# The sample's rows in the down projection: 32 columns of float32 weights, four matmuls on the four quarters of a bank

## The chip, the cores and the metric

The kernel runs on one core of one Trainium2 chip. The metric is the device time of one execution in microseconds (us). The clock of TensorE that the profile calls granted is 1.00 at 2.4 GHz and 0.50 at 1.2 GHz.

## What is computed

One step of a one-layer encoder: a norm, a combined projection, window attention and a gated mixing side by side, an output projection, then a feed-forward part, with a final norm. There are 1024 rows of a prompt and 32 rows of a running stream, called the sample. All is float32. The part that matters:

```
def swiglu(h, w_gate, w_up, w_down):
    return (jax.nn.silu(h @ w_gate) * (h @ w_up)) @ w_down

yp = yp + swiglu(rms_norm(yp, g_ffn[l]), w_gate[l], w_up[l], w_down[l])   # 1024 rows
ys = ys + swiglu(rms_norm(ys, g_ffn[l]), w_gate[l], w_up[l], w_down[l])   # 32 rows, the sample
```

D_MODEL is 1024, D_FF 2816: w_down is 2816 x 1024, and its product with the hidden rows is the down projection.

## The kernel before

A float32 factor of the large products is split in two float32r parts, a rounded one (hi, a cast on ScalarE) and the remainder (lo, a subtraction on VectorE, `low`). A product is three matmuls, hi*hi, hi*lo and lo*hi (`three_passes`, lines 1004 to 1006). The prompt's feed-forward products are further cut to seven products of half-size blocks (Strassen's way).

The down projection is the last large part. It runs in 8 stages, n = 0 to 7. A stage takes one form of the weights (a quarter of w_down, 11 pairs of 128 rows by 512 columns, or a sum of quarters) and one form of the hidden rows, each fetched in six groups (`GROUP_PAIRS`: 2, 2, 2, 2, 2 and 1 pairs). For each group SyncE issues the transfer (`load_w`, `load_x`) to one of three landing places, ScalarE casts (`form_hi`, lines 1663 and 1677), VectorE makes the remainder (`form_lo`, line 1749, a helper's), and TensorE multiplies. There are rings of 8 places for weights (`w_dn`) and rows (`x_dn`); a cast into a place waits until TensorE has finished the group that was there (`group_done`). A stage is four tiles of 128 rows by 512 columns (`down_tile`, t = 0 to 3), 33 matmuls each, summed in one bank of PSUM per tile.

The sample takes no part in the seven products. Its 32 rows go through the four plain quarters of w_down, in stages 0, 1, 4 and 5 (`PLAIN_OF`, `down_sample`, lines 1319 to 1344), with the same weight places: in stages 0, 1 and 4 ahead of the last tile, and stage 5 is the sample alone. The sample's rows, hi and lo side by side, are the stationary operand with 64 columns (`sample_act`), and two matmuls per pair run over the weights' hi and lo part. The result is 64 partitions of a bank: 0 to 31 from the rows' hi part, 32 to 63 from the lo part. Stages 0 and 1 sum the left 512 output columns in bank 0, stages 4 and 5 the right ones in bank 7 (`SAMPLE_BANKS`).

`sample_act` is made from `sample_in` by `sample_act_hi` (ScalarE, line 1685) and `sample_act_lo` (VectorE, line 2178), for the even half ahead of stage 0's work and for the odd half at its end.

VectorE adds both parts to the sample's row sums (`add_sample`, line 2202): half 0 in stage 1, after the remainders of groups 0 to 3 of stage 2, and half 1 in stage 5, after the remainders for stage 6. The second addition waits for the first. TensorE waits for half 0 (`sample_added` 1) before the first tile of stage 2, which takes bank 0 again, and for half 1 (`sample_added` 2) before the fourth tile of stage 6, which takes bank 7.

Every engine works in the order in which its instructions are written.

Three other places of the kernel, in attention and mixing, multiply float32 operands with no split: `mix` (line 1106, 128 columns), `scores` (lines 1126 to 1138; 1126 and 1127 are the sample's, with 32 columns of weights) and `probs_v` (line 1176, 64 columns of weights; the first head's result goes to partitions 0 to 63 of the bank, the second's to 64 to 127).

Of the kernel before, what the change touches and what calls it, by code (L numbers as in the profile page):

```python
# [11 lines left out]
P = 128  # L12
# [53 lines left out]
SAMPLE_BANKS = [DOWN_B[0], DOWN_B[3]]  # L66
PIECES = 4
# [151 lines left out]
def build(nc, a, o):  # L219
# [3 lines left out]
    with ExitStack() as ctx:  # L223
# [3 lines left out]
        def sem(name):  # L227
            return ctx.enter_context(nc.semaphore(name))
# [67 lines left out]
        def place(name, shape, at, dt=F32):  # L296
# [36 lines left out]
        sample_act = [place("sample_act_even", [P, CHUNKS, 2, DEC], h_at + 60928, F32R),  # L333
                      place("sample_act_odd", [P, CHUNKS, 2, DEC], h_at + 63744, F32R)]
# [129 lines left out]
        sample_hi = sem("sample_hi")  # L464
        sample_lo = sem("sample_lo")
# [531 lines left out]
        def _(pe):  # L997
# [323 lines left out]
            def down_sample(n):  # L1321
# [7 lines left out]
                if n in (0, 1):  # L1329
                    pe.wait_ge(sample_lo, odd + 1)  # L1330
                for g, pairs in enumerate(GROUP_PAIRS):
                    k = GROUPS_A_FORM * n + g
                    pe.wait_ge(w_dn_lo, k + 1)
                    for c in range(pairs):
                        both = sample_act[odd][:, GROUP * g + c, :, :].rearrange("p h t -> p (h t)")
                        out = ps[0:2 * DEC, SAMPLE_BANKS[h], :]
                        w = [w_dn[k % RING][:, v, c, :] for v in range(2)]
                        end = not first and g == GROUPS_A_FORM - 1 and c == pairs - 1
                        mm(out, both, w[0], start=first and g == 0 and c == 0, stop=False)  # L1339
                        last = mm(out, both, w[1], start=False, stop=end)  # L1340
# [16 lines left out]
        def _(act):  # L1357
# [327 lines left out]
            def sample_act_hi(x):  # L1685
                act.wait_ge(sample_landed[x], 16)
                act.wait_ge(product_done, product_count(STEPS - 1, P3, 1))
                nc.scalar.copy(sample_act[x][:, :, 0, :], sample_in[x][:, :, :]).then_inc(sample_hi, 1)

# [26 lines left out]
            sample_act_hi(0)  # L1716
            for n in range(STAGES - 1):
                copies = n in (0, 1, 3)
                if n != 5:
# [14 lines left out]
                    if n == 0:  # L1734
                        sample_act_hi(1)
# [11 lines left out]
        def _(dve):  # L1747
# [430 lines left out]
            def sample_act_lo(x):  # L2178
                dve.wait_ge(sample_hi, x + 1)
                low(sample_act[x][:, :, 1, :], sample_in[x][:, :, :], sample_act[x][:, :, 0, :]).then_inc(sample_lo, 1)  # L2180

# [20 lines left out]
            def add_sample(h):  # L2202
# [7 lines left out]
                nc.vector.tensor_tensor(y, ps[DEC:2 * DEC, SAMPLE_BANKS[h], :], y, ALU.add).then_inc(low_added, 1)  # L2210
                dve.wait_ge(low_added, h + 2)
# [16 lines left out]
            for n in range(STAGES):  # L2228
# [30 lines left out]
                if n == 0:  # L2259
                    sample_act_lo(1)  # L2260
# [30 lines left out]
```

## Time and profile before

| | |
|---|---|
| median of 3 executions | 1084.46 us (1083.86, 1084.46, 1087.53) |
| the profiled execution | 1087.48 us, of which the span of the instructions is 1085.6 us |
| busy share of the span: TensorE, VectorE, ScalarE, GpSimd | 95%, 59%, 37%, 36% |
| down projection, from its first wait to its last tile | about 822 to 1078 us |
| mean granted clock of TensorE | 0.984 |

PE is TensorE's matmul, PEld its weight load (which overlaps it), DVE VectorE, ACT ScalarE, POOL GpSimd, SP SyncE. Times are from the start of the span. The page gives each engine's busy time and the chain of work that ended last, in shares of the span. The duration of a matmul in the trace holds the time that it takes to run through the array: successive matmuls overlap, and their distance is read from start to start. The idle time in brackets is that just before the instruction, and the name behind the arrow is what ended it. In the views by windows a stretch has each engine's busy time, its number of instructions, the granted clock and what the transfers moved.

### The profile page before, as it was taken

The numbers are of one execution on the slowest core, as the hardware profiler recorded it, in microseconds if no ns is written. First come the engines' busy times: TensorE is split into PE (matmuls) and PEld (weight loads), VectorE is DVE, ScalarE is ACT, GpSimd is POOL, SyncE is SP. The second block draws the span as 40 slices with busy tenths as digits, with TensorE's granted clock in tenths as the row PEclk, the third lists the DMA queues.
The fourth block names the chain that finished last, engine by engine and source line by source line (L and its number), as shares of the span: only waits on it lengthen the run. The fifth ranks groups of instructions, "written<-read, shape, count | busy, mean of one in ns | idle before, by whom it ended". The sixth has DMA issues, their size and how long they took to land.

```text
span 1085.6 us, 19541 instructions
## 1 busy us (share of the span) xinstructions
PE 1033.4 (95%) x7160; PEld 948.9 (87%) x7160; DVE 638.5 (59%) x947; ACT 396.3 (37%) x771; POOL 388.0 (36%) x445
## 2 busy tenths in 40 slices
PE   5999999999999799999999999999997999999697
PEld 4999998888886699999999999999996777877485
DVE  5376547655544767657657656666747326552654
ACT  5412244444322433333333333333324423431551
POOL 2011100000001348658658668667653002020245
PEclk9999999999999799999999999999998999999899
DMA  8311332002224335454454464364356846642844
GB/s 274 97 32 41 94 67 60 21 1 85 91 98 121 90 92 158 128 163 142 130 174 136 121 190 136 115 188 144 107 165 250 294 164 213 206 138 92 306 140 160
DMA packets 171778, 147.19 MB, mean 136 GB/s; under 512 B 22096, under 2 KB 143504, under 8 KB 171728
## 3 DMA queue, kind: packets, MB, share of 16 engines
q1 hardware_dynamic: 171728, 146.51, 43.2%
q8 instruction: 33, 0.54, 0.2%
q14 instruction: 17, 0.14, 0.0%
HBM read 105.52 MB, written 41.06 MB: 135 GB/s over the span
## 4 chain that ended last, share of the span: by engine, by line
PE 89%; DVE 5%; DMA 3%; ACT 1%; issue 1%; SPq 0%; POOL 0%; POOLq 0%; ACTq 0%; DVEq 0%
PE ps L1004 27%; PE ps L1005 27%; PE ps L1006 27%; DMA xd_in<-act_scratch 2%; PE ps L1041 1%; DVE w_dn L1749 1%; DVE x_dn L1749 1%; DMA wd_in<-t_scratch 1%; PE ps L1176 1%; PE ps L1154 1%; PE ps L1106 1%; PE ps L1339 1%; PE ps L1340 1%; PE ps L1138 1%; DVE x_forms L1749 1%
## 5 line engine op out<-in xcount | busy, mean ns | idle before, releaser
L1004 PE MATMUL ps<-x_forms,w_forms 128*128 128x256 f32 (+1 forms) x1232 | 354.6, 288 | 9.9 <-DVE w_forms L1749 6.8
L1005 PE MATMUL ps<-x_forms,w_forms 128*128 128x256 f32 (+1 forms) x1232 | 355.3, 288 | 0.0
L1006 PE MATMUL ps<-x_forms,w_forms 128*128 128x256 f32 (+1 forms) x1232 | 354.1, 287 | 0.0
L1004 PEld LDWEIGHTS ps<-x_forms,w_forms 128*128 128x128 f32 x1232 | 236.8, 192 | 10.7 <-issue 6.1
L1006 PEld LDWEIGHTS ps<-x_forms,w_forms 128*128 128x128 f32 x1232 | 236.4, 192 | 0.0
L1005 PEld LDWEIGHTS ps<-x_forms,w_forms 128*128 128x128 f32 x1232 | 236.2, 192 | 0.0
L1004 PE MATMUL ps<-w_dn,x_dn 128*128 128x512 f32 x308 | 123.0, 399 | 20.6 <-issue 9.9
L1005 PE MATMUL ps<-w_dn,x_dn 128*128 128x512 f32 x308 | 122.1, 396 | 0.0
L1006 PE MATMUL ps<-w_dn,x_dn 128*128 128x512 f32 x308 | 121.7, 395 | 0.0
L1749 DVE TENSOR_TENSOR w_forms<-w_sums,w_forms 128x512 fp32r<-128x512 f32 x88 | 74.1, 843 | 68.2 <-ACT w_forms L1547 67.7
L1749 DVE TENSOR_TENSOR w_dn<-wd_in,w_dn 128x1024 fp32r<-128x1024 f32 (+1 forms) x48 | 61.1, 1277 | 78.4 <-ACT w_dn L1663 77.8
L1547 ACT CAST w_forms<-w_sums 128x512 fp32r<-128x512 f32 x88 | 54.4, 621 | 130.8 <-PE ps L1006 130.8
L857 POOL TENSOR_SCALAR meansq<-sumsq 128x1 f32<-128x1 f32 (+1 forms) x27 | 9.8, 365 | 257.4 <-ACT xn_ffn L1387 226.0
L1004 PEld LDWEIGHTS ps<-w_dn,x_dn 128*128 128x128 f32 x308 | 59.1, 192 | 36.3 <-issue 21.8
L1663 ACT CAST w_dn<-wd_in 128x1024 fp32r<-128x1024 f32 (+1 forms) x48 | 46.9, 977 | 89.9 <-PE ps L1006 61.0
L1006 PEld LDWEIGHTS ps<-w_dn,x_dn 128*128 128x128 f32 x308 | 59.1, 192 | 12.7
L1005 PEld LDWEIGHTS ps<-w_dn,x_dn 128*128 128x128 f32 x308 | 59.2, 192 | 12.1
L1749 DVE TENSOR_TENSOR x_dn<-xd_in,x_dn 128x1024 fp32r<-128x1024 f32 (+1 forms) x42 | 53.9, 1285 | 4.8 <-ACT x_dn L1677 4.5
L971 POOL TENSOR_TENSOR y_acc_even<-resid,down_u 128x512 f32<-128x512 f32 x4 | 7.0, 1745 | 118.5 <-DVE down_u L2188 75.5
L1749 DVE TENSOR_TENSOR w_forms<-w_stage_even,w_forms 128x512 fp32r<-128x512 f32 x33 | 34.3, 1040 | 25.2 <-ACT w_forms L1547 25.2
L2065 DVE TENSOR_TENSOR ffn_q<-ffn_q 128x256 f32<-128x256 f32 (+1 forms) x44 | 24.2, 550 | 36.9 <-ACT ffn_q L1566 36.9
L1677 ACT CAST x_dn<-xd_in 128x1024 fp32r<-128x1024 f32 (+1 forms) x42 | 41.0, 978 | 11.5 <-DMA xd_in<-act_scratch 11.5
(242 smaller groups left out, 2076.9 us busy)
## 6 DMA issues: line engine op xcount, KB each, us to landing
xd_in<-act_scratch SPq DMA_DIRECT2D x35, 512.0 KB, 5.8
t_raw<-in_w_down SPq DMA_DIRECT2D x88, 128.0 KB, 2.6
act_scratch<-act_sums SPq DMA_DIRECT2D x22, 512.0 KB, 3.8
wd_in<-in_w_down SPq DMA_DIRECT2D x20, 512.0 KB, 6.3
wd_in<-t_scratch SPq DMA_DIRECT2D x20, 512.0 KB, 4.7
stage<-in_w_in SPq DMA_DIRECT2D x28, 256.0 KB, 3.6
w_stage_even<-in_w_gate SPq DMA_DIRECT2D x22, 256.0 KB, 3.3
w_stage_even<-in_w_up SPq DMA_DIRECT2D x22, 256.0 KB, 4.5
```

The source lines that it names most:

```text
L1004: mm(out, wh, xh, start=first, stop=False, skip_group_check=onto)
L1005: mm(out, wh, xl, start=False, stop=False, skip_group_check=onto)
L1006: return mm(out, wl, xh, start=False, stop=last, skip_group_check=onto)
L1041: t = turn(out[:, k, 0:n], src[:, P * k:P * k + P], ident[rows, rows])
L1106: t = mm(out[:, P * x:P * x + n], vn[0:n, g % 2, i, :], wsp_t[0:n, g, 0:n], start=True, stop=True)
L1138: last = mm(out[DH:P, at:at + P], cat[hp, j, odd:odd + DH], k_t[hp, even:even + P], start=True, stop=True)
L1154: t = turn(ps[:, 6, at:at + P], probs[:, u % 3, 2 * h + x, :], ident[:, :])
L1547: nc.scalar.copy(wf[:, n, 0, :, :], src).then_inc(w_form_hi, 1)
L1663: nc.scalar.copy(w_dn[k % RING][:, 0, 0:pairs, :], wd_in[k % STAGED_FORMS][:, 0:pairs, :]).then_inc(w_dn_hi, 1)
L1677: nc.scalar.copy(x_dn[k % RING][:, 0, 0:pairs, :], xd_in[k % STAGED_FORMS][:, 0:pairs, :]).then_inc(x_dn_hi, 1)
L1749: return nc.vector.tensor_tensor(out, x, hi.bitcast(F32), ALU.subtract)
L2065: nc.vector.tensor_tensor(pq[:, j, 0, 0:w], pq[:, j, 0, 0:w], pq[:, j, 1, 0:w], ALU.add).then_inc(q_ready, 1)
```

## The change

The sample's rows stay float32 as they are fetched: `sample_act` and the two steps that made it are gone. A matmul takes 32 columns of `sample_in` as weights and runs over the hi part or the lo part of w_down, read as float32. Each of the 22 matmuls of a stage writes 32 partitions of the bank; its place m counts on through both stages of a half, and m % 4 chooses the quarter (`QUARTERS`). So four sums of 32 rows stand in a bank at the end, and `add_sample` adds them one after another, in four steps where there were two. TensorE waits for the landing of `sample_in` where it waited for `sample_lo`.

```diff
--- before.py
+++ after.py
@@ -64,6 +64,11 @@
 STAGED_FORMS = 3
 DOWN_A, DOWN_B = [3, 5, 2, 4], [0, 1, 6, 7]
 SAMPLE_BANKS = [DOWN_B[0], DOWN_B[3]]
+
+
+
+QUARTERS = [slice(DEC * x, DEC * x + DEC) for x in range(4)]
+SAMPLE_MATMULS = 4 * CHUNKS
 PIECES = 4
 LAST_ORDER = [0, 2, 4, 6, 8, 1, 3, 5, 7]
 
@@ -330,8 +335,6 @@
         xd_in = [place(f"xd_in_{x}", [P, GROUP, 512], work_at + y) for x, y in enumerate((24576, 28672, 20480))]
         sample_in = [place("sample_in_even", [P, CHUNKS, DEC], h_at + 8192),
                      place("sample_in_odd", [P, CHUNKS, DEC], h_at + 43008)]
-        sample_act = [place("sample_act_even", [P, CHUNKS, 2, DEC], h_at + 60928, F32R),
-                      place("sample_act_odd", [P, CHUNKS, 2, DEC], h_at + 63744, F32R)]
         y_even = place("y_acc_even", [P, TILES, D], work_at + 40960)
         y_odd = place("y_acc_odd", [P, TILES, D], work_at)
         y_sample = place("y_acc_sample", [DEC, D], work_at + 57344)
@@ -461,8 +464,6 @@
         wd_in_landed = [sem(f"wd_in_landed{x}") for x in range(STAGED_FORMS)]
         xd_in_landed = [sem(f"xd_in_landed{x}") for x in range(STAGED_FORMS)]
         sample_landed = [sem(f"sample_landed{x}") for x in range(2)]
-        sample_hi = sem("sample_hi")
-        sample_lo = sem("sample_lo")
         sample_back = sem("sample_back")
         resid_landed = [sem(f"resid_landed{x}") for x in range(2)]
         resid_used = sem("resid_used")
@@ -1327,17 +1328,17 @@
                 if n == 4:
                     pe.wait_ge(u2_down, TILES)
                 if n in (0, 1):
-                    pe.wait_ge(sample_lo, odd + 1)
+                    pe.wait_ge(sample_landed[odd], 16)
+                m = 0 if first else SAMPLE_MATMULS // 2
                 for g, pairs in enumerate(GROUP_PAIRS):
                     k = GROUPS_A_FORM * n + g
                     pe.wait_ge(w_dn_lo, k + 1)
                     for c in range(pairs):
-                        both = sample_act[odd][:, GROUP * g + c, :, :].rearrange("p h t -> p (h t)")
-                        out = ps[0:2 * DEC, SAMPLE_BANKS[h], :]
-                        w = [w_dn[k % RING][:, v, c, :] for v in range(2)]
-                        end = not first and g == GROUPS_A_FORM - 1 and c == pairs - 1
-                        mm(out, both, w[0], start=first and g == 0 and c == 0, stop=False)
-                        last = mm(out, both, w[1], start=False, stop=end)
+                        for v in range(2):
+                            last = mm(ps[QUARTERS[m % 4], SAMPLE_BANKS[h], :], sample_in[odd][:, GROUP * g + c, :],
+                                      w_dn[k % RING][:, v, c, :].bitcast(F32),
+                                      start=m < 4, stop=m >= SAMPLE_MATMULS - 4)
+                            m += 1
                     if n == 5:
                         last.then_inc(group_done, 1)
                 if n == 1:
@@ -1682,11 +1683,6 @@
                 if n != 5:
                     act_hi(GROUPS_A_FORM * PRODUCT_STAGE.index(n) + g)
 
-            def sample_act_hi(x):
-                act.wait_ge(sample_landed[x], 16)
-                act.wait_ge(product_done, product_count(STEPS - 1, P3, 1))
-                nc.scalar.copy(sample_act[x][:, :, 0, :], sample_in[x][:, :, :]).then_inc(sample_hi, 1)
-
             def copy_out(n, t):
 
                 dst, copied = {0: (du[:, t, :], u_copied), 1: (y_even[:, t, 0:512], c11_ready),
@@ -1713,7 +1709,6 @@
             silu_c12(last, 1, 1)
             form_hi(0, 4)
             form_hi(0, 5)
-            sample_act_hi(0)
             for n in range(STAGES - 1):
                 copies = n in (0, 1, 3)
                 if n != 5:
@@ -1731,8 +1726,6 @@
                         copy_out(n, TILES - 1)
                     form_hi(n + 1, 4)
                     form_hi(n + 1, 5)
-                    if n == 0:
-                        sample_act_hi(1)
                     if n == 4:
                         for g in range(GROUPS_A_FORM):
                             act_hi(GROUPS_A_FORM * PRODUCT_STAGE.index(6) + g)
@@ -2175,10 +2168,6 @@
                 if n != 5:
                     act_lo(GROUPS_A_FORM * PRODUCT_STAGE.index(n) + g)
 
-            def sample_act_lo(x):
-                dve.wait_ge(sample_hi, x + 1)
-                low(sample_act[x][:, :, 1, :], sample_in[x][:, :, :], sample_act[x][:, :, 0, :]).then_inc(sample_lo, 1)
-
             def add_tile(n, t):
 
                 a, b = ps[:, DOWN_A[t], :], ps[:, DOWN_B[t], :]
@@ -2207,9 +2196,10 @@
                     dve.wait_ge(sample_back, 16)
                 else:
                     dve.wait_ge(group_done, groups_with(5, GROUPS_A_FORM - 1))
-                nc.vector.tensor_tensor(y, ps[DEC:2 * DEC, SAMPLE_BANKS[h], :], y, ALU.add).then_inc(low_added, 1)
-                dve.wait_ge(low_added, h + 2)
-                nc.vector.tensor_tensor(y, ps[0:DEC, SAMPLE_BANKS[h], :], y, ALU.add).then_inc(sample_added, 1)
+                for x in range(3):
+                    nc.vector.tensor_tensor(y, ps[QUARTERS[x], SAMPLE_BANKS[h], :], y, ALU.add).then_inc(low_added, 1)
+                    dve.wait_ge(low_added, 3 * h + x + 2)
+                nc.vector.tensor_tensor(y, ps[QUARTERS[3], SAMPLE_BANKS[h], :], y, ALU.add).then_inc(sample_added, 1)
 
             last = STEPS - 1
             second_u(last, 0)
@@ -2224,7 +2214,6 @@
             hidden(last, 1, 1)
             form_lo(0, 4)
             form_lo(0, 5)
-            sample_act_lo(0)
             for n in range(STAGES):
                 added = n in (2, 4, 6, 7)
                 if n == 5:
@@ -2256,8 +2245,6 @@
                 if n < STAGES - 1:
                     form_lo(n + 1, 4)
                     form_lo(n + 1, 5)
-                if n == 0:
-                    sample_act_lo(1)
                 if n == 4:
                     for g in range(GROUPS_A_FORM):
                         act_lo(GROUPS_A_FORM * PRODUCT_STAGE.index(6) + g)
```

## Rows read from the trace of the kernel before

**Rows 1.** The page: busy time of engines, share of the span, instructions.
```profile
PE 1033.4 (95%) x7160; PEld 948.9 (87%) x7160; DVE 638.5 (59%) x947; ACT 396.3 (37%) x771; POOL 388.0 (36%) x445
```

**Rows 2.** The page: the chain that ended last, shares by engine.
```profile
PE 89%; DVE 5%; DMA 3%; ACT 1%; issue 1%; SPq 0%; POOL 0%; POOLq 0%; ACTq 0%; DVEq 0%
```

**Rows 3.** Windows: length, busy us of PE PEld DVE ACT POOL, PEclk, DMA, GB/s.
```profile
853.00:859.00 6.00, 6.00 (x28) 3.72 (x27) 3.41 (x3) 3.06 (x4) 0.00 (x0) 1.00 1.05 385
...
1000.00:1005.40 5.40, 5.40 (x24) 2.91 (x22) 4.21 (x5) 2.78 (x4) 0.00 (x0) 1.00 0.72 266
1005.40:1015.30 9.90, 0.01 (x2) 0.04 (x1) 6.17 (x6) 5.38 (x6) 0.00 (x0) 0.73 0.83 291
```

**Rows 4.** Timeline of TensorE, 850 to 862 us: start, duration, instruction.
```profile
852.92 0.39 PE L1006 MATMUL ps<-w_dn,x_dn 128*128 128x512 f32 x1
853.14 0.40 PE L1339 MATMUL ps<-w_dn,sample_act_even 128*64 128x512 f32 x1
...
858.21 0.40 PE L1004 MATMUL ps<-w_dn,x_dn 128*128 128x512 f32 x1
```

**Rows 5.** Timeline of TensorE, 75.9 to 77.6 us: float32, 128 columns.
```profile
75.88 1.95 PE L1106 MATMUL ps<-wsp_t,work 128*128 128x128 f32 x16
```

**Rows 6.** Timeline of TensorE, 160.6 to 162.9 us: float32 on array parts.
```profile
160.73 0.29 PE L1005 MATMUL ps<-h_late,wbuf 128*128 128x288 f32 x1
160.87 0.29 PE L1006 MATMUL ps<-h_late,wbuf 128*128 128x288 f32 x1
161.09 0.26 PE L1126 MATMUL ps<-work 64*32 64x32 f32 x4
161.18 0.29 PE L1127 MATMUL ps<-work 64*32 64x64 f32 x4
...
161.98 0.73 PE L1176 MATMUL ps<-work 128*64 128x64 f32 x16
162.64 0.40 PE L1004 MATMUL ps<-h_late,wbuf 128*128 128x288 f32 x1
162.88 0.30 PE L1005 MATMUL ps<-h_late,wbuf 128*128 128x288 f32 x1
```

**Rows 7.** Timeline of ScalarE, 985 to 1030 us: a cast.
```profile
994.31 1.05 ACT L1663 CAST w_dn<-wd_in 128x1024 fp32r<-128x1024 f32 x1 [23.64 <-PE ps L1006]
```

**Rows 8.** Timeline of VectorE, 893 to 903.5 us.
```profile
895.92 1.23 DVE L1749 TENSOR_TENSOR w_dn<-wd_in,w_dn 128x1024 fp32r<-128x1024 f32 x1 [16.34 <-ACT w_dn L1663]
...
900.58 0.68 DVE L2210 TENSOR_TENSOR y_acc_sample<-ps,y_acc_sample 32x512 f32<-32x512 f32 x1
901.30 0.68 DVE L2212 TENSOR_TENSOR y_acc_sample<-ps,y_acc_sample 32x512 f32<-32x512 f32 x1
902.47 1.23 DVE L1749 TENSOR_TENSOR w_dn<-wd_in,w_dn 128x1024 fp32r<-128x1024 f32 x1 [0.49 <-ACT w_dn L1663]
```

**Rows 9.** Timeline of TensorE, 900 to 902.8 us: the start of stage 2.
```profile
902.04 0.50 PE L1004 MATMUL ps<-w_dn,x_dn 128*128 128x512 f32 x1 [1.17 <-DVE y_acc_sample L2212]
```

**Rows 10.** Timeline of VectorE, 1022 to 1042 us: second half.
```profile
1024.01 0.68 DVE L2210 TENSOR_TENSOR y_acc_sample<-ps,y_acc_sample 32x512 f32<-32x512 f32 x1
```

**Rows 11.** Tile sample_act_even (min/median/max ns, starts); TensorE at 833 us.
```profile
L1688 ACT CAST sample_act_even<-sample_in_even x1: 480/480/480, 831.3 to 831.3; 128x352 fp32r<-128x352 f32 x1
L1749 DVE TENSOR_TENSOR sample_act_even<-sample_in_even,sample_act_even x1: 1047/1047/1047, 835.2 to 835.2; 128x352 fp32r<-128x352 f32 x1
...
833.12 0.77 PE L1004 MATMUL ps<-w_dn,x_dn 128*128 128x512 f32 x1 [4.86 <-DVE x_dn L1749]
```

**Rows 12.** Pauses of TensorE in its timeline, and windows at half clock.
```profile
971.86 0.47 PE L1004 MATMUL ps<-w_dn,x_dn 128*128 128x512 f32 x1 [1.74 <-DVE x_dn L1749]
...
351.37 0.55 PE L1004 MATMUL ps<-x_forms,w_forms 128*128 128x256 f32 x1 [2.33 <-DVE w_forms L1749]
...
351.20:354.60 3.40, 2.90 (x12) 0.50 0.05 13
371.70:378.50 6.80, 5.67 (x25) 0.50 0.26 75
```

## The prediction, made before the changed kernel was run

> **What bounds the kernel now.** The page first: 1085.6 us of span, TensorE busy for 95% of it, VectorE for 59%, ScalarE for 37% [rows 1]; the chain that ended last is 89% TensorE and 5% VectorE [rows 2]. So two things cost time here: time added to TensorE's stream where nothing waits behind it, and work added to another engine while TensorE stands waiting for it. The windows by stage sort the four places where the sample's rows run in the down projection (stages 0, 1, 4 and 5): from 853 to 859 us TensorE is busy throughout at the full clock, in 1000 to 1005.4 us as well, but then it stands still until 1015.3 us [rows 3]. Then the timelines: TensorE around one sample block, VectorE around the first addition of the sample's sums.
>
> **The sample block as it is.** One block is 22 matmuls of 64 columns of weights by 512; the first starts at 853.14 and the first of the next tile at 858.21, so it takes 5.06 us, 0.230 each [rows 4]. There are four of them, starting near 853, 888, 988 and 1000 us. Durations overlap (390 ns each); only the distance of starts counts. Entering it costs nothing that can be seen: from the last full-width start at 852.92 it is 0.22 us, the usual distance.
>
> **The same block in float32.** 22 matmuls again. A float32 matmul leaves two records here: the block of mixing matmuls shows 16 records for 8 matmuls of 128 columns, in 1.95 us with the last one's 0.275, so (1.95 - 0.275)/15 = 0.112 us a record, 0.87 ns a column [rows 5]. The float32r matmul of 512 columns takes 0.2275, 0.44 ns a column. So float32 costs, per record, twice, and per matmul four times as much. At 512 columns a record is about 0.432 us (128 columns take 0.112, 64 take 0.058 by the next row; 0.83 ns a column and 5 ns fixed), a matmul 0.863.
>
> What it gets back depends on whether matmuls on different quarters run side by side. The probs-times-v matmuls (line 1176: 8 matmuls, 16 records, 64 columns each, half of them to the upper 64 partitions of the bank and half to the lower) are the nearest case: 16 records in 0.73 us with 0.222 for the last, so 0.51 us from first start to last, 0.034 a record [rows 6]. One after another they would need 15 x 0.056 = 0.84. So two column halves do run at once, at the full rate of each, though they are not issued alternately. I take the same for four quarters. Six of the 22 matmuls fall to the fullest quarter: 12 x 0.432 = 5.18 us.
>
> Then the seams. On leaving the tiled block at line 1176 the next full-width matmul starts at 162.64, while the last tiled record started at 161.98 + 0.51 = 162.49 and needs 0.06: a drain of 0.09; and that matmul's successor comes 0.24 later instead of 0.13, so its weight load lies open, 0.11. Going in: 0.22 us from the last full-width start at 160.87 to the first at line 1126, instead of 0.13, again 0.09 [rows 6]; the first load of 32 columns I put at 0.03 (below the 0.11 of a 128-column one). Together 0.32. **Block after: 5.50 us, 0.44 more.** The bounds of this term: 5.18 - 5.06 = +0.12 with no seams at all; 22 x 0.863 + 0.32 = 19.3 us with no overlap, +14.2.
>
> Which blocks count? Those of stages 0 and 1 lie ahead of the last tile of their stage; in TensorE's timeline no wait lies between the one that ends at 833.12 [rows 11] and the one that ends at 902.04 [rows 9]. Stage 4's lies ahead of the tile whose finished groups release the casts of the next weights, so all that follows moves with it. Stage 5's is followed by 9.9 us of standing still [rows 3], set by a chain of casts and transfers that begins at 994.31 us with the release of a buffer by stage 4's last tile [rows 7]; the stage-5 block may grow by nearly 10 us before anything sees it. So 3 x 0.44 = **+1.3 us**, with 0.44 more hidden.
>
> **The additions.** Each half of the sample's result is now added in four steps instead of two. VectorE's timeline at the end of stage 1: remainders from 895.92 on, then the two additions at 900.58 and 901.30, 0.72 apart (the second waits for the first) [rows 8]; TensorE stands still until 902.04, which the timeline puts down to the second addition [rows 9]. Two more steps on exactly this path: **+1.44 us**. Behind them on VectorE queues the remainder at 902.47 (which waited 0.49 for ScalarE, so it is pushed by 0.95 only) and TensorE, itself 1.44 later, needs it not before its fifth group, 5.5 us into the stage. The other half's additions, at 1024.01, release only TensorE's fourth tile of stage 6 (three tiles of 33 matmuls, 7.5 us each, behind 1015.3, so some 14 us later) [rows 10]: nothing.
>
> **What goes.** The sample's rows are no longer split: one cast of 0.48 us and one subtraction of 1.05 for the even half, and the same pair for the odd half near 870 us. They start at 831.3 and 835.2 us; TensorE's stall before stage 0's last groups ended at 833.12, on a remainder queued ahead of that subtraction [rows 11], and it waits for nothing from there until 900 us. Worth nothing; if the stall before them had been theirs, 1.05.
>
> **The clock.** The pause at 902.04 has 1.17 us of idle time by the timeline and grows to 2.61. Does TensorE keep its 2.4 GHz through it? The one that ends at 971.86, with 1.74 us idle, kept it; the one that ends at 351.37, 2.33 us after some light transposing, did not: from 351.2 on the granted clock is 0.50, 1.2 GHz, for 3.4 us [rows 12]. 2.61 is beyond the one that lost it. 3.4 us at half rate lose about 1.6 us; elsewhere it was 6.8 us at half rate, 3.4 lost. I take **+1.6 us**, as a little likelier than not; the bounds are 0 and 3.4.
>
> **Sum.** 1.3 + 1.44 + 1.6 = +4.3 us on the profiled execution's 1087.48 (span 1085.6), so 1091.8. The three runs shown have their median at 1084.46, 3.0 us lower; the sum carries over, 1088.8. A measurement of this kernel tells apart about 0.3%, 3.25 us: below 1081.2 is faster, above 1087.7 slower.
>
> **The rivals.**
> *The clock holds.* The other terms alone, +2.8: 1087.2, within the 0.3%. For it: the pause of 1.74 us kept the clock, and the one of 2.33 had transposes, not dense matmuls, ahead of it.
> *Four quarters don't run four abreast.* The trace shows two at a time, never four, and four float32 streams of 512 columns read twice the data per us of what the float32r stream reads. At two abreast a block takes 11 x 0.863 + 0.32 = 9.8 us, +4.8; three blocks 14.3, with additions and clock +17.4: 1101.8. One at a time: +14.2 x 3, the stage-5 block sticking out by 4.3, +50: 1134. Something between four and two, say 6.4 us a block, gives +4.0 + 3.0 = +7: 1091.5. It decides as soon as a record's distance on one quarter exceeds 0.43.
> The Trainium skill (TensorE: Matmul & The Clock Gate, "Measured speedup vs the span model") gives 2.38 times for three column tiles of 32 by 512, which speaks against the full four; as an estimate, at 2.38/3 of the ideal rate a block takes 5.18/0.79 + 0.32 = 6.9 us, and the sum would be +8.5.
> The same skill (TensorEngine Tiling (Array Packing), "Key Properties") says that a change of tiling mode drains the engine; the 0.09 us going in and out agree [rows 6].
> *The other side: faster.* One mechanism: a matmul with only 32 columns of float32 weights needs one pass a column, not two per record. A record of 512 columns then takes 0.23, the block 12 x 0.23 + 0.32 = 3.1, a gain of 2.0 in each of three, and with the additions and the clock the whole -2.9: 1081.5; with the clock kept 1080.0. It decides from a record below 0.35 us (block 4.5, three gains of 0.5, which outweigh the additions). Against it: line 1126 and 1127 have weights of 32 columns, and 8 records of 32 and 64 columns, two row halves abreast, fill 161.09 to 161.25 at the ordinary 0.03 and 0.06 each [rows 6].
> *Nothing comes of it.* The additions are absorbed because VectorE gets to them sooner: then +1.3 and no change of the clock, 1085.8. Against it: VectorE is at work without a break from 895.92, on groups released by TensorE itself.
>
> **How the numbers follow.** Forecast with clock loss 0.40; clock holds 0.26; quarters at part speed or less 0.22; additions absorbed 0.08; faster mechanism 0.04. Likeliest: 1088.8, its own range 1087.5 to 1091. The range of 8 in 10 leaves out the fast case and the two-abreast and serial cases (some 0.12), and takes in 1085.8 and the partly abreast ones: 1085.2 to 1097. Above 0.3%: 0.38 of the forecast, 0.21 of the part-speed case, and 0.05 of the case with the clock held, which stands 0.5 below the line: 0.64. Faster by as much: most of its one mechanism, 0.03. Same: the rest, 0.33.
>
> **What the profile after would show.** Two records per sample matmul, 44 per block, with four starting within some 0.1 us and the next four 0.43 later; the block from first start to the next tile's first 5.5 us. Four additions 0.72 apart from about 901.5 us on, and TensorE's pause there 3.0 us start to start. The granted clock at 0.50 from some 904 us for 3.4 us, or not. The pause after stage 5 shorter by 0.4, with the same end relative to stage 4. Wrong if the records on a quarter stand more than 0.45 apart, if a seam costs several tenths more, or if the pause at stage 2 doesn't grow by 1.4.

## The result and the profile after

| | before | changed |
|---|---|---|
| median of 20 executions | 1085.25 us | 1087.88 us |
| lowest and highest | 1082.01, 1087.59 | 1085.58, 1091.09 |
| ratio, 95% interval | | 1.003 (1.0019 to 1.004) |
| profiled execution, span | 1087.48, 1085.6 us | 1087.68, 1085.9 us |

The changed kernel is slower by 2.6 us in the medians, 3.3 by the ratio, 2.1 to 4.3 by its interval: the kind of change that was forecast (+4.3), at about two thirds of it. Whether it is over the 0.3% that the prediction took as the line can't be said: by the medians it is 0.24%, by the ratio 0.30%.

The two profiled executions differ by only 0.2 us, which says little. In the one of the changed kernel the last full-width matmul before the first sample block starts at 850.23 us, in that of the kernel before at 852.92 [rows 4], ahead of anything that was changed: earlier pauses and clock losses fell out differently. So spans aren't compared here, but stretches. From that matmul to the end of the span it is 232.7 us before and 235.7 after, +3.0.

This +3.0 is one execution of each kernel. Both were profiled once more later (experiments 11 and 12): there the same stretch is 232.2 and 238.1 us. Most of the added 2.5 us of the second changed profile is the pause after stage 5, 11.82 us in place of 9.97. So a single stretch settles nothing to the microsecond; the terms below are read place by place.

Timeline of TensorE in the changed kernel around the first sample block (start, duration, instruction, count; the 44 records of the block are merged):

```profile
850.23 0.39 PE L1007 MATMUL ps<-w_dn,x_dn 128*128 128x512 f32 x1
850.55 5.34 PE L1338 MATMUL ps<-w_dn,sample_in_even 128*32 128x512 f32 x44
855.82 0.50 PE L1005 MATMUL ps<-w_dn,x_dn 128*128 128x512 f32 x1
856.16 0.40 PE L1006 MATMUL ps<-w_dn,x_dn 128*128 128x512 f32 x1
```

44 records in 5.34 us, with 0.59 for the last one's own duration. The next tile starts 5.59 us after the last full-width matmul, where [rows 4] have 5.29; its second matmul comes 0.34 later and not 0.23, the open weight load. So a block takes 5.59 - 0.23 + 0.11 = 5.47 us, 0.41 more than before.

The same timeline in shorter windows, up to 850.75 and up to 851.3 us, shows the first four records and then the first eight (they end 0.42 us apart):

```profile
850.55 0.64 PE L1338 MATMUL ps<-w_dn,sample_in_even 128*32 128x512 f32 x4
850.55 1.06 PE L1338 MATMUL ps<-w_dn,sample_in_even 128*32 128x512 f32 x8
```

One record lasts 0.59 us, so four of them in 0.64 have started within 0.05: four quarters side by side.

The last full-width matmuls ahead of the second block, before and then changed, check the 0.41 over a whole stage:

```profile
887.92 0.39 PE L1006 MATMUL ps<-w_dn,x_dn 128*128 128x512 f32 x1
...
885.69 0.39 PE L1007 MATMUL ps<-w_dn,x_dn 128*128 128x512 f32 x1
```

From 852.92 to 887.92 it is 35.00 us, from 850.23 to 885.69 it is 35.46: +0.46 a block. The missing 0.05 lies in the next few full-width matmuls, which still start some hundredths further apart. Three blocks are 1.2 to 1.4 us.

The line of the sample's matmuls in the changed kernel, both halves (count, least/median/most ns, first and last start), and the timeline of VectorE and TensorE at the start of stage 2:

```profile
L1338 PE MATMUL ps<-w_dn,sample_in_even x88: 592/592/617, 850.5 to 1005.3; 128*32 128x512 f32 x88
L1338 PE MATMUL ps<-w_dn,sample_in_odd x88: 592/592/617, 886.0 to 992.3; 128*32 128x512 f32 x88
...
897.54 1.22 DVE L1742 TENSOR_TENSOR x_dn<-xd_in,x_dn 128x1024 fp32r<-128x1024 f32 x1
898.68 2.11 DVE L2200 TENSOR_TENSOR y_acc_sample<-ps,y_acc_sample 32x512 f32<-32x512 f32 x3
900.82 0.69 DVE L2202 TENSOR_TENSOR y_acc_sample<-ps,y_acc_sample 32x512 f32<-32x512 f32 x1
901.44 1.20 DVE L1742 TENSOR_TENSOR w_dn<-wd_in,w_dn 128x1024 fp32r<-128x1024 f32 x1
...
898.71 0.39 PE L1007 MATMUL ps<-w_dn,x_dn 128*128 128x512 f32 x1
901.56 0.79 PE L1005 MATMUL ps<-w_dn,x_dn 128*128 128x512 f32 x1 [2.47 <-DVE y_acc_sample L2202]
902.16 0.63 PE L1006 MATMUL ps<-w_dn,x_dn 128*128 128x512 f32 x1
902.58 0.63 PE L1007 MATMUL ps<-w_dn,x_dn 128*128 128x512 f32 x1
...
971.70 0.47 PE L1005 MATMUL ps<-w_dn,x_dn 128*128 128x512 f32 x1 [1.74 <-DVE x_dn L1742]
```

Four additions behind the same remainder, and TensorE idle for 2.47 us where [rows 9] have 1.17: +1.30. After it the matmuls stand 0.43 apart and last 0.63: the clock is at half. (The last line, a wait at stage 4, is needed under experiment 3.) The windows of the changed kernel (length, busy us of PE PEld DVE ACT POOL, granted clock, DMA share, GB/s) show the clock there, the block and the pause after stage 5:

```profile
850.00:856.00 6.00, 6.00 (x48) 1.80 (x47) 3.40 (x3) 3.06 (x4) 0.00 (x0) 1.00 1.04 383
1005.40:1015.90 10.50, 0.53 (x5) 0.05 (x1) 6.21 (x7) 5.38 (x6) 0.00 (x0) 0.74 0.83 272
...
901.20:904.60 3.40, 3.04 (x7) 2.46 (x8) 3.40 (x5) 3.40 (x5) 0.00 (x0) 0.50 0.61 191
904.60:908.00 3.40, 3.40 (x16) 2.79 (x16) 0.38 (x1) 1.06 (x2) 0.00 (x0) 1.00 0.91 240
```

7 matmuls in 3.4 us at half clock, 16 in the next 3.4. TensorE stood idle for the first 0.36 us of the slow window, so less than half of 3.4 is lost; experiment 3 gives 1.4 us.

### The profile page after: what moved, and what is told of

Its sections match the earlier page's. It is cut to its first block, busy times and chain, and to the rows that moved or that the text cites. A ratio compares the mean times of both kernels' runs of the same rounds, so it can differ in the third digit from the quotient of the medians.

```text
span 1085.9 us, 19715 instructions
## 1 busy us (share of the span) xinstructions
PE 1033.1 (95%) x7248; PEld 940.8 (87%) x7248; DVE 640.0 (59%) x949; ACT 395.4 (36%) x769; POOL 389.7 (36%) x445
## 4 chain that ended last, share of the span: by engine, by line
PE 88%; DVE 6%; DMA 2%; issue 2%; ACT 1%; POOL 0%; SPq 0%; POOLq 0%; ACTq 0%; DVEq 0%
PE ps L1005 27%; PE ps L1006 26%; PE ps L1007 26%; PE ps L1338 2%; PE ps L1042 1%; DMA xd_in<-act_scratch 1%; PE ps L1177 1%; PE ps L1155 1%; DMA out_state_gmlp_v_sample<-work 1%; DVE x_dn L1742 1%; PE ps L1139 1%; DVE w_dn L1742 1%; DVE work L1827 1%; DVE ln_st L1821 1%; DMA gain<-in_g_mix 0%
```

## The experiments

The theory to test: the difference is made of three blocks at 0.41 us, two additions in TensorE's pause at stage 2 (1.3 us), and the clock behind that pause. All ratios are to the kernel before, with 95% intervals. It ran anew beside each set of experiments, and the ratios are taken within a set: its median was 1085.39 us beside experiments 1 to 4, 1085.11 beside 5 to 8 and 1086.08 beside 9 and 10. Experiments 6 and 7 were executed twice each, 8 six times, 9 seven times, the others twelve times.

**1. Two of the four additions left out (changed kernel).**

```diff
-                for x in range(3):
-                    nc.vector.tensor_tensor(y, ps[QUARTERS[x], SAMPLE_BANKS[h], :], y, ALU.add).then_inc(low_added, 1)
-                    dve.wait_ge(low_added, 3 * h + x + 2)
-                nc.vector.tensor_tensor(y, ps[QUARTERS[3], SAMPLE_BANKS[h], :], y, ALU.add).then_inc(sample_added, 1)
+                nc.vector.tensor_tensor(y, ps[DEC:2 * DEC, SAMPLE_BANKS[h], :], y, ALU.add).then_inc(low_added, 1)
+                dve.wait_ge(low_added, h + 2)
+                nc.vector.tensor_tensor(y, ps[0:DEC, SAMPLE_BANKS[h], :], y, ALU.add).then_inc(sample_added, 1)
```

> The changed kernel with two of the four additions per half left out: quarters 2 and 3 of the bank are not added, so the sample's rows are incomplete. Theory (a block costs 0.41 us more, the additions 1.3 us more through TensorE's pause at stage 2, the longer pause sometimes costs the clock): TensorE's idle time before stage 2 falls back from 2.5 to about 1.2 us, the granted clock stays 1.00 there, and what is left over the kernel before is 3 blocks x 0.41 = 1.2 us, ratio 1.0011. Rival A (the float32 blocks carry all of the difference, the additions are covered): the pause stays as it is and the ratio at 1.003.

Measured: 1.0007 (0.9995 to 1.002), median 1085.79 us. TensorE's timeline at stage 2 in this kernel:

```profile
899.28 0.39 PE L1007 MATMUL ps<-w_dn,x_dn 128*128 128x512 f32 x1
900.81 0.50 PE L1005 MATMUL ps<-w_dn,x_dn 128*128 128x512 f32 x1 [1.14 <-DVE y_acc_sample L2201]
901.15 0.40 PE L1006 MATMUL ps<-w_dn,x_dn 128*128 128x512 f32 x1
```

The pause is back at its old length and the clock stays. Rival A's unchanged pause is refuted by this; the time fits the theory's 1.0011 and excludes 1.003. Its interval holds 1 as well: the blocks' 1.2 to 1.4 us are too small for these times, and rest on the timelines and on experiments 6 and 7.

**2. Four additions in the kernel before.**

```diff
-                nc.vector.tensor_tensor(y, ps[DEC:2 * DEC, SAMPLE_BANKS[h], :], y, ALU.add).then_inc(low_added, 1)
-                dve.wait_ge(low_added, h + 2)
+                for x, q in enumerate((1, 1, 0)):
+                    nc.vector.tensor_tensor(y, ps[DEC * q:DEC * q + DEC, SAMPLE_BANKS[h], :], y, ALU.add).then_inc(low_added, 1)
+                    dve.wait_ge(low_added, 3 * h + x + 2)
```

> The kernel before with four additions per half in place of two: each of the two partition ranges is added twice, so the sample's rows are wrong; the matmuls are as before. Theory: the pause at stage 2 grows by 1.3 to 1.4 us, to 2.5 us idle; +1.3 us, and up to 1.7 more in executions in which the clock is lost behind it: ratio 1.0012 to 1.0028. Rival A: within 0.0005 of 1. The second half's additions show in neither case.

Measured: 1.0024 (1.0011 to 1.0036), 2.6 us. Its timeline and the window behind the pause:

```profile
901.56 0.50 PE L1004 MATMUL ps<-w_dn,x_dn 128*128 128x512 f32 x1 [2.59 <-DVE y_acc_sample L2213]
...
902.20:905.60 3.40, 3.40 (x10) 0.50 0.57 183
```

The additions alone, with old matmuls, make most of the difference: 2.59 - 1.17 = 1.42 us of pause, and the clock behind it. Rival A, within 0.0005 of 1, is excluded.

**3. The pause filled with nine matmuls (changed kernel).**

```diff
+                    pe.wait_ge(c12_ready, 2 * STEPS - 1 + t // 2)
                     if t == 0:
+                        k = GROUPS_A_FORM * n
+                        pe.wait_ge(w_dn_lo, k + 1)
+                        pe.wait_ge(x_dn_lo, k + 1)
+                        for _ in range(9):
+                            mm(ps[:, DOWN_B[1], :], x_dn[k % RING][:, 0, 0, 0:P], w_dn[k % RING][:, 0, 0, :],
+                               start=True, stop=True)
                         pe.wait_ge(sample_added, 1)
-                    pe.wait_ge(c12_ready, 2 * STEPS - 1 + t // 2)
```

> The changed kernel with 9 matmuls of 128 x 512 on stage 2's own first group, written to a bank that the second tile starts anew, before TensorE waits for the additions: 2.05 us of work in a pause of 2.5 us. Theory: no path is longer, the clock stays at 1.00 after the pause, and the time is that of the changed kernel less what the clock costs on average (0.5 to 1.6 us): +2.5 us on the kernel before without any of it, ratio 1.0023. Rival B (the clock falls as often in both kernels and costs nothing more in the changed one): the same as the changed kernel, 1.003, or more if the extra matmuls delay the tile.

Measured: 1.0016 (1.0003 to 1.003), median 1086.53 us. The windows at stage 2 show the full clock with 2.97 and 3.40 us of work in them; then TensorE's first matmul of stage 2 and the one behind the wait at stage 4:

```profile
899.00:902.40 3.40, 2.97 (x13) 1.00 0.64 245
902.40:905.80 3.40, 3.40 (x16) 1.00 0.82 252
...
900.50 0.50 PE L1005 MATMUL ps<-w_dn,x_dn 128*128 128x512 f32 x1 [0.43 <-DVE y_acc_sample L2208]
969.24 0.47 PE L1005 MATMUL ps<-w_dn,x_dn 128*128 128x512 f32 x1 [1.73 <-DVE x_dn L1748]
```

From one to the other it is 68.74 us; in the changed kernel, with the same wait at its end, it is 971.70 - 901.56 = 70.14. So the clock loss costs 1.4 us there. In experiment 2, against the kernel before and up to the first wait at stage 4 (68.03 and 66.45 us), it costs 1.6. By the times the direction is the theory's, 1.5 us less than the changed kernel by the ratios, but the two intervals overlap and this one reaches rival B's 1.003, so the average price of the clock isn't measured by this. What the profiles do show is that it is lost in some executions and not in others. Five profiled executions have the pause of 2.5 to 2.6 us idle: the changed kernel, its second profile (experiment 12) and experiment 2 lost it for 3.4 us, experiments 8 and 10 kept it. The windows behind the pause in experiment 12, then in 8 and in 10:

```profile
899.90:903.30 3.40, 3.00 (x7) 0.50 0.63 202
...
900.40:903.80 3.40, 3.15 (x14) 1.00 0.58 183
...
902.00:905.40 3.40, 3.07 (x13) 1.00 0.63 216
```

Once 1.6 and twice 1.4 us in five is 0.9 on average, an estimate from five executions. The pause of 1.1 to 1.2 us, which was there before, lost it in none of the four profiles that have it (the kernel before twice, experiments 1 and 6).

**4 and 5. The first half summed in bank 7 (changed kernel, and kernel before).** TensorE then waits for its additions before the fourth tile of stage 2, and VectorE adds after all remainders of the stage.

```diff
-SAMPLE_BANKS = [DOWN_B[0], DOWN_B[3]]
+SAMPLE_BANKS = [DOWN_B[3], DOWN_B[3]]
...
                 elif p == P6:
-                    if t == 0:
+                    if t == TILES - 1:
                         pe.wait_ge(sample_added, 1)
...
-                if n == 1:
-                    add_sample(0)
                 if added:
                     add_tile(n, TILES - 1)
                 if n < STAGES - 1:
                     form_lo(n + 1, 4)
                     form_lo(n + 1, 5)
+                if n == 1:
+                    add_sample(0)
```

> The changed kernel with the sample's first half summed in bank 7 too: TensorE waits for its additions before the fourth tile of stage 2 and not the first, and VectorE adds after the remainders of stage 2. Theory: the pause at stage 2 goes, all of it (2.5 us idle, with the clock loss behind it), the four additions cost nothing; against the kernel before +1.2 us of blocks less its own pause of 1.17 us: ratio 1.000. Rival A: 1.002, since only the small pause that was there before is saved. Rival C (VectorE's remainders for stage 2, not the additions, release it at nearly the same time): a pause of over 1 us stays and the time is that of the changed kernel, 1.003.

> The kernel before with the sample's first half in bank 7 as well, TensorE waiting for its two additions before the fourth tile of stage 2, VectorE adding after the remainders of stage 2. Theory: its pause of 1.17 us at stage 2 goes and nothing else changes; it is faster than the changed kernel with the same edit by the blocks, 1.2 us: ratio 0.9989, or lower by as much as the same edit gave in the changed kernel beyond its price. Rival C (the remainders set the start of stage 2 as well): part of the pause stays and the ratio is above 0.9995.

Measured: 0.9987 (0.9977 to 0.9997) for the changed kernel with it, 0.9986 (0.9976 to 0.9996) for the kernel before with it; medians 1084.07 and 1084.16 us. In both, TensorE's waits from 880 to 960 us are empty: the pause at stage 2 is wholly the additions', and rivals A and C fall. Two things came out other than expected. Experiment 4 was to be at 1.000 and is below it, by 0.0003 to 0.0023. And 1.2 us of blocks should lie between the two kernels, which came out alike (the intervals allow it). What the two profiles differ in besides is the first of the two waits at stage 4, below: experiment 5 has it (0.70 us idle), experiment 4 has not. That can be a part of both; that it is so in the medians isn't shown.

**6 and 7. Two quarters, and one quarter (changed kernel).** The quarter is chosen by m % 2, with two additions; then always the first, with one.

```diff
-                            last = mm(ps[QUARTERS[m % 4], SAMPLE_BANKS[h], :], sample_in[odd][:, GROUP * g + c, :],
+                            last = mm(ps[QUARTERS[m % 2], SAMPLE_BANKS[h], :], sample_in[odd][:, GROUP * g + c, :],
                                       w_dn[k % RING][:, v, c, :].bitcast(F32),
-                                      start=m < 4, stop=m >= SAMPLE_MATMULS - 4)
+                                      start=m < 2, stop=m >= SAMPLE_MATMULS - 2)
```

> The changed kernel with only two quarters of the bank used (m % 2), and so two additions per half. Theory (a quarter's records stand 0.43 us apart whatever the others do): a block takes 11 x 0.863 + 0.3 = 9.8 us, 4.8 more than before, three of them on the path and the fourth in the pause behind stage 5: +14.2 us with the additions as before, 1099.5. Rival D (the four streams of the changed kernel are as fast as two can be, the shared part being the data read): a block of 5.5 us again, and the time of the two-additions kernel, +1.2.

> The changed kernel with one quarter of the bank used for all 22 matmuls of a block and one addition per half. Theory: a block takes 22 x 0.863 + 0.3 = 19.3 us, 14.2 more than before; three on the path make 42.7, stage 5's block sticks out of its pause by about 4.3, one addition less at stage 2 gives back 0.7: about +46 us, 1131. Rival D: records of one quarter can follow each other faster than 0.43, and a block takes under 15 us.

Measured: 1.0124 (1.0101 to 1.0147), median 1099.49 us, and 1.0382 (1.0358 to 1.0407), 1127.56. The blocks, with two quarters and then with one:

```profile
850.28 0.39 PE L1007 MATMUL ps<-w_dn,x_dn 128*128 128x512 f32 x1
850.60 9.64 PE L1338 MATMUL ps<-w_dn,sample_in_even 128*32 128x512 f32 x44
860.16 0.50 PE L1005 MATMUL ps<-w_dn,x_dn 128*128 128x512 f32 x1
...
850.34 0.39 PE L1007 MATMUL ps<-w_dn,x_dn 128*128 128x512 f32 x1
850.66 19.07 PE L1338 MATMUL ps<-w_dn,sample_in_even 128*32 128x512 f32 x44
869.66 0.50 PE L1005 MATMUL ps<-w_dn,x_dn 128*128 128x512 f32 x1
```

Reckoned as above, 9.76 and 19.2 us a block. Of the 44 records a quarter gets 44, 22 or at most 12, and from the first to the last of them, without the last one's 0.59 us, it is (19.07 - 0.59)/43, (9.64 - 0.59)/21 and (5.34 - 0.59)/11: 0.43 us each, whether one, two or four quarters are in use. Rival D falls. With one quarter the time came out some 4.5 us below the +46 that was expected, outside the interval. A part of that had been left out. The block of stage 5 now fills the pause after it whole, and with the pause the half clock behind it goes; from there to the end of the span it is 68.4 us in place of 70.3, 1.9 less:

```profile
1003.00:1032.00 29.00, 29.00 (x89) 12.80 (x88) 1.38 (x2) 0.00 (x0) 0.00 (x0) 1.00 0.04 14
1032.00:1060.00 28.00, 28.00 (x84) 11.90 (x83) 15.19 (x14) 13.16 (x14) 0.00 (x0) 1.00 0.59 197
```

And TensorE waits 0.31 us for the one addition in place of 1.17, 0.9 less where 0.7 was expected. 42.4 of three blocks, 4.2 of the fourth, less 1.9, less 0.9 gives 43.8, the difference of the two profiles from the first block to the end of the span (276.5 and 232.7), against 41.5 (38.8 to 44.2) measured. What is left, 2.3 us, is inside the interval of two executions and isn't explained.

**8. The split of the sample's rows put back (changed kernel).** Its result is read by nobody.

```diff
+            def sample_act_hi(x):
+                act.wait_ge(sample_landed[x], 16)
+                act.wait_ge(product_done, product_count(STEPS - 1, P3, 1))
+                nc.scalar.copy(sample_act[x][:, :, 0, :], sample_in[x][:, :, :]).then_inc(sample_hi, 1)
...
+            def sample_act_lo(x):
+                dve.wait_ge(sample_hi, x + 1)
+                low(sample_act[x][:, :, 1, :], sample_in[x][:, :, :], sample_act[x][:, :, 0, :]).then_inc(sample_lo, 1)
```

> The changed kernel with the cast on ScalarE and the subtraction on VectorE of the sample's rows put back at their old places; nobody reads their result. Theory: they start behind the last remainder that TensorE waits for, so TensorE's waits between 820 and 900 us stay as they are and the time is the changed kernel's, 1.003 of the kernel before. Rival E: their removal had given something back; the time then rises by up to 1 us over the changed kernel's, ratio 1.004.

Measured: 1.0032 (1.0017 to 1.0048). TensorE's waits ahead of stage 2 (line, total us, times, longest), here from 820 to 900 us and in the changed kernel from 818 to 896:

```profile
PE ps L1009 <- DVE x_dn L1754: 6.4, 2, 4.9
...
PE ps L1005 <- DVE x_dn L1742: 6.4, 2, 4.9
```

The waits are the same, as the theory has it. The time decides nothing between the theory and rival E: both 1.003 and 1.004 lie in the interval. So taking the split away is worth nothing that can be seen ahead of stage 2, and nothing over some 2 us in the whole; whether it bears on stage 4 is taken up next.

**9 to 12. The two waits at stage 4.** In the profile of the kernel before TensorE waits twice for a remainder at stage 4, 0.88 and 1.74 us; in that of the changed kernel once, 1.74. (The expectations below give the same waits as 1.04 and 1.91.) TensorE's waits from 955 to 975 us, before and after, and VectorE's and GpSimd's timelines there, before and then after:

```profile
PE ps L1004 <- DVE x_dn L1749: 2.6, 2, 1.7
PE ps L1005 <- DVE x_dn L1742: 1.7, 1, 1.7
...
963.78 2.34 DVE L1749 TENSOR_TENSOR w_dn<-wd_in,w_dn 128x1024 fp32r<-128x1024 f32 x1 [1.92 <-ACT w_dn L1663]
963.74 1.29 POOL L971 TENSOR_TENSOR y_acc_even<-resid,down_u 128x512 f32<-128x512 f32 x1 [43.05 <-DMA resid<-y_scratch]
...
964.71 1.23 DVE L1742 TENSOR_TENSOR w_dn<-wd_in,w_dn 128x1024 fp32r<-128x1024 f32 x1 [1.92 <-ACT w_dn L1664]
964.70 2.38 POOL L972 TENSOR_TENSOR y_acc_even<-resid,down_u 128x512 f32<-128x512 f32 x1 [43.08 <-DMA resid<-y_scratch]
```

VectorE's remainder and GpSimd's addition start within some hundredths of a microsecond of each other, and one of the two takes about double. Among the profiles so far the split seemed to sort them: both waits in the kernel before and in experiments 2, 5 and 8, which have the split, one in the changed kernel and in 1, 3, 4 and 6, which haven't. But experiment 7 has no split, and both waits, 0.86 and 1.74 us. VectorE and GpSimd there:

```profile
988.71 2.32 DVE L1742 TENSOR_TENSOR w_dn<-wd_in,w_dn 128x1024 fp32r<-128x1024 f32 x1 [1.92 <-ACT w_dn L1664]
988.65 1.30 POOL L972 TENSOR_TENSOR y_acc_even<-resid,down_u 128x512 f32<-128x512 f32 x1 [43.02 <-DMA resid<-y_scratch]
```

To test it: both kernels profiled once more with nothing edited, and two timed kernels in which the transfers of residual rows 2 and 3, whose landing starts GpSimd, are issued later:

```diff
                     load_w(GROUPS_A_FORM * n + g)
+                    if n == 5 and g == 2:
+                        load_resid(2)
+                        load_resid(3)
...
-                if n in (4, 6):
-                    for k in ((2, 3) if n == 4 else (4, 5)):
+                if n == 6:
+                    for k in (4, 5):
                         load_resid(k)
```

> The kernel before with two edits: the sample's first half in bank 7, and the transfers of residual rows 2 and 3 issued after the third weight transfer of stage 5 and no longer ahead of the first. In the kernel before, their landing starts GpSimd at 963.7 us, beside VectorE's last remainders for stage 4, which then take 2.3 and 1.8 us in place of 1.2 and 0.7, while TensorE stands for 1.04 and 1.91 us. Theory F (GpSimd's two additions beside them slow the remainders, and by that TensorE): the remainders keep 1.2 and 0.7 us, both waits go but for some tenths, 2.5 us; with the 1.2 to 1.5 us of the bank edit -3.9 us, ratio 0.9964. Rival G (the remainders are late by their own number, whatever GpSimd does): the waits stay, 0.9986.

> The changed kernel with the same later transfer of residual rows 2 and 3. Its profile shows one wait of 1.91 us there and not the one of 1.04, since VectorE's first remainder (1.22 us) got ahead of GpSimd. Theory F: that wait goes, 1.8 us less than the changed kernel, 1.0013 of the kernel before. If the changed kernel usually has both waits, as the kernel before, 2.6 less, 1.0006. Rival G: no change, 1.003.

> The kernel before, profiled once more, for the order of GpSimd's and VectorE's first instructions at the start of stage 4 and for the clock behind the pause at stage 2. If the removed split makes the difference at stage 4, this has both waits (1.04 and 1.91 us) again; if it is a race between a landing and VectorE's start, it may have either. The clock stays at 1.00 behind the pause of 1.2 us at stage 2.

> The changed kernel, profiled once more, for the same two places. If the removed split makes the difference at stage 4, this has the one wait of 1.9 us only; if it is a race, it may have both. The clock behind the pause of 2.5 us at stage 2 is 0.50 for 3.4 us or 1.00 throughout, depending on the execution.

Measured: the kernel before, profiled again, has one wait only (the first line), the changed kernel one again (the second):

```profile
PE ps L1004 <- DVE x_dn L1749: 1.8, 1, 1.8
PE ps L1005 <- DVE x_dn L1742: 1.8, 1, 1.8
```

So the kernel before has it both ways, and the sorting by the split falls: it is a race between a landing and VectorE's start, worth 1.1 us from stage 2 to the second wait (69.82 us in the first profile of the kernel before, 68.72 in the second), which the first profile happened to lose. Whether the kernels without the split win it more often stays open: they did in six of seven profiles, those with it in one of five. If those shares held, the change would get back some 0.7 us there; that is an estimate from twelve executions, and below what experiment 8 can tell.

The order of the starts sorts all twelve profiles that have the two instructions side by side, those of experiments 11 and 12 among them. In the five with both waits GpSimd starts first, by 0.04 to 0.24 us. In the seven with one wait VectorE starts first, by up to 0.36, or the two start within 0.01.

With the later transfers, bank 7 and the matmuls of before (experiment 9) the ratio is 0.9963 (0.9946 to 0.9979), median 1081.77 us, faster than both kernels. Its remainders at stage 4:

```profile
959.24 1.23 DVE L1752 TENSOR_TENSOR w_dn<-wd_in,w_dn 128x1024 fp32r<-128x1024 f32 x1 [1.92 <-ACT w_dn L1666]
960.38 1.22 DVE L1752 TENSOR_TENSOR x_dn<-xd_in,x_dn 128x1024 fp32r<-128x1024 f32 x1
961.52 0.69 DVE L1752 TENSOR_TENSOR w_dn<-wd_in,w_dn 128x512 fp32r<-128x512 f32 x1
962.12 0.68 DVE L1752 TENSOR_TENSOR x_dn<-xd_in,x_dn 128x512 fp32r<-128x512 f32 x1
```

1.2 and 0.7 us each, no wait of TensorE between 840 us and the end of stage 4, and GpSimd starts at 968.57. The changed kernel with the later transfers (experiment 10) comes to 0.9996 (0.9981 to 1.0011); its only wait there is the one for the additions, 2.5 us. Theory F holds for the remainders and the waits, and G, 0.9986 and 1.003, lies outside both intervals. Experiment 10 came out below both of its forecasts, 1.0013 and 1.0006; its interval holds the second and not the first.

## Why the prediction was right, and where it was off

The measured 1087.88 us lies inside the range of 1085.2 to 1097, which was wide for a change of 4.3 us: +2.6 us against the forecast +4.3. The time itself is only 0.9 us below the forecast 1088.8; that nearness is luck, since the forecast stood on the kernel before at 1084.46, and its twenty executions have their median at 1085.25. The mechanism was right: the blocks, the additions in TensorE's pause and the clock are each found in the trace. The term that was mis-sized is the clock.

**The block.** 5.50 us forecast, 5.47 measured; +0.44 forecast, +0.41 measured at the block and +0.46 over the whole stage. Each part held: two records per matmul, 0.43 us apart on a quarter, four quarters side by side, open seams. The step that was a guess, from two column halves at once to four, was the one that mattered, and experiments 6 and 7 show it by its counterpart: 9.76 and 19.2 against the forecast 9.8 and 19.3. The rival of part-speed quarters falls, and that of one pass a column. The Trainium skill (TensorE: Matmul & The Clock Gate, "Measured speedup vs the span model") has 2.38 for three column tiles; here, with float32 in a stream of 22, four bring a block from 19.2 to 5.47. Without the 0.3 us of seams that is 18.9 and 5.17 us of work, 3.66 times less, and more than 22/6 = 3.67 isn't possible, since the fullest quarter has 6 of the 22 matmuls. The measurement decides: with this many matmuls in a row four quarters run at the full rate of each.

**Which blocks count.** Three on the path, the fourth in the pause behind stage 5, which is 9.97 us idle in place of 9.89: the 0.4 by which it was to shrink can't be seen, since its end moves by far more from execution to execution: 9.97 and 11.82 us in the two profiles of the changed kernel, 8.7 to 11.8 in all profiles with blocks of the old or the new length. What moves it stays open. Experiment 6 bears the count out: 3 x 4.70 = 14.1 us by its blocks, 13.5 (11.0 to 16.0) measured, and the pause after stage 5 is down to 6.78 us; four blocks would make 18.8.

**The additions.** 1.44 forecast, 1.30 measured, and 1.42 with the old matmuls in experiment 2: four of them run at 0.71 us each from the end of the last remainder. With the float32 blocks TensorE reaches its pause a little later against them; the last matmul ahead of it starts 0.03 us behind the first addition, where in the kernel before it starts 0.10 ahead of it. Experiments 1, 2 and 4 place the term: out, in alone, and moved off the path.

**The clock.** Forecast as lost, with the chance of 0.4 set against 0.26 for held. Both happen: it fell in three of five profiles. As a term of the median it was mis-sized: 1.4 to 1.6 us when it falls, about 0.9 on average, by an estimate that no timed run confirms. The form of the forecast, one case or the other for the whole measurement, was wrong; it is a share of the executions.

**What goes.** Forecast at nothing, and experiment 8 agrees as far as the waits ahead of stage 2 go.

**The sum as measured:** 1.4 of blocks, 1.3 of additions and about 0.9 of clock make 3.6, against 2.1 to 4.3. What the argument didn't have is the race at stage 4, 1.1 us either way between single profiles; in the first pair of profiles it takes 1.1 off the changed kernel's +1.4, +1.3 and +1.4, and leaves 3.0, which is what the stretches show. Nor did it have the pause after stage 5, whose length differs by 1.9 us between two profiles of one kernel.

## What to carry to other kernels

Matmuls with 32 columns of weights in float32 are as cheap here, four at a time on the quarters of a bank, as the float32r ones of 64 columns with the split, to within a tenth (5.47 us against 5.06 for 22): count six matmuls' records for 22 and 0.3 us of seams. But each further quarter is one more addition, and it isn't the engine's load that decides what that costs but whether another engine stands waiting behind it: here 1.3 us and a share of a clock loss, and no wait at all once the sums stood in a bank that is needed later. Before a change is costed against a profile, look for starts within some hundredths of a microsecond of each other on engines that slow one another; such a place differs from execution to execution, and a second profile of the same kernel tells it.

## What the runs showed of the hardware that was not expected

Four streams of float32 columns on four quarters run at the rate of one: 0.43 us per record of 512 columns with one, two or four quarters in use. A VectorE subtraction of 128 x 1024 and a GpSimd addition of 128 x 512 that start together don't share evenly: the one that starts first keeps its usual time (1.2 or 1.3 us) and the other takes 2.0 to 2.4. It is so in all twelve profiles that have the pair, down to differences that the trace hardly resolves (963.74 and 963.78, 964.70 and 964.71); the next ones on both engines then take 1.7 to 2.3 each. The clock behind a pause of 2.5 to 2.6 us was halved in three profiles and kept in two.
